# One root chain for the norms of four query tiles, spread back by TensorE

**Trace summary.** One profiled execution on the slowest core, in us unless ns is written; L12 is line 12 of the kernel. 1 busy time (PEld: TensorE's weight loads), 2 busy tenths in 40 slices (PEclk: granted clock), 3 DMA queues, 4 the chain that ended last, 5 costly groups with the idle time before them and its releaser, 6 DMA issues.

```text
span 1134.4 us, 13645 instructions
## 1 busy us (share of the span) xinstructions
PE 1123.2 (99%) x5075; PEld 899.5 (79%) x5075; DVE 570.4 (50%) x787; ACT 437.4 (39%) x682; POOL 106.4 (9%) x146
## 2 busy tenths in 40 slices
PE   8999999999999999999999999999999999999998
PEld 7777678888888888888877774688888888888887
DVE  6678877434434433242565788666433443441321
ACT  5545445323223322131446667644322322332210
POOL 6000000001001000000202211000100100100000
PEclk9999999999999999999999999999999999999999
DMA  6512223323333322322332210122332333322231
GB/s 192 195 56 75 75 64 103 112 93 93 95 106 95 92 93 99 105 94 79 85 94 81 76 37 2 56 93 93 93 111 92 92 94 105 98 91 95 84 124 52
DMA packets 83961, 103.90 MB, mean 92 GB/s; under 512 B 9547, under 2 KB 60432, under 8 KB 83792
## 3 DMA queue, kind: packets, MB, share of 16 engines
q1 hardware_dynamic: 82848, 103.04, 29.2%
q0 software_dynamic: 1056, 0.30, 0.1%
q10 hardware_dynamic: 16, 0.00, 0.0%
HBM read 101.23 MB, written 2.10 MB: 91 GB/s over the span
## 4 chain that ended last, share of the span: by engine, by line
PE 94%; DVE 5%; ACT 1%; issue 1%; ACTq 0%; DVEq 0%
PE ps L1635 29%; PE ps L1637 29%; PE ps L1636 29%; PE ps L1668 2%; PE ps L2023 1%; PE ps L2051 1%; DVE e_pT L1253 1%; DVE o_p L1521 0%; PE ps L2038 0%; DVE w_lo L1084 0%; DVE tiny L1512 0%; PE ps L1756 0%; PE ps L1688 0%; DVE e_sc L1245 0%; DVE acc L1258 0%
## 5 line engine op out<-in xcount | busy, mean ns | idle before, releaser
L1084 DVE TENSOR_TENSOR w_lo<-raw,w_hi 128x1024 fp32r<-128x1024 f32 (+2 forms) x194 | 227.8, 1181 | 425.9 <-ACT w_hi L675 423.1
L675 ACT ACTIVATE w_hi<-raw 128x1024 fp32r<-128x1024 f32 (+2 forms) x194 | 195.7, 1016 | 463.3 <-PE ps L1637 446.1
L1635 PE MATMUL ps<-h_hi,w_hi 128*128 128x512 f32 x928 | 367.3, 396 | 2.2 <-DVE w_lo L1084 1.1
L1637 PE MATMUL ps<-h_hi,w_lo 128*128 128x512 f32 x928 | 361.4, 389 | 0.0
L1636 PE MATMUL ps<-h_lo,w_hi 128*128 128x512 f32 x928 | 361.3, 389 | 0.0
L1635 PEld LDWEIGHTS ps<-h_hi,w_hi 128*128 128x128 f32 x928 | 174.2, 188 | 43.4 <-issue 6.1
L1636 PEld LDWEIGHTS ps<-h_lo,w_hi 128*128 128x128 f32 x928 | 174.3, 188 | 38.3 <-issue 2.6
L1637 PEld LDWEIGHTS ps<-h_hi,w_lo 128*128 128x128 f32 x928 | 174.2, 188 | 36.5
L566 POOL TENSOR_TENSOR ffn_t<-ffn_t,row_scale 128x512 f32<-128x512 f32 x40 | 50.9, 1294 | 641.1 <-ACT ffn_t L853 641.1
L1635 PE MATMUL ps<-w_hi,act_hi 128*128 128x512 f32 x176 | 68.6, 390 | 0.0
L1637 PE MATMUL ps<-w_hi,act_lo 128*128 128x512 f32 x176 | 68.5, 389 | 0.0
(11 more groups left out here) (276 smaller groups left out, 1214.5 us busy)
## 6 DMA issues: line engine op xcount, KB each, us to landing
raw<-in_w_ffn_in SPq DMA_DIRECT2D x88, 512.0 KB, 3.5
raw<-in_w_ffn_out SPq DMA_DIRECT2D x44, 512.0 KB, 3.7
raw<-in_e_w_in SPq DMA_DIRECT2D x18, 512.0 KB, 3.7
raw<-in_o_w_in SPq DMA_DIRECT2D x8, 512.0 KB, 3.6
raw<-in_o_w_out SPq DMA_DIRECT2D x8, 512.0 KB, 3.5
x_tok<-in_x SPq DMA_DIRECT2D x4, 512.0 KB, 4.0
raw<-in_e_w_out SPq DMA_DIRECT2D x8, 256.0 KB, 3.8
raw<-in_e_w_out SPq DMA_DIRECT2D x4, 512.0 KB, 4.0
```

Of the source, the lines that this page charges most:

```text
L675: ins = act.activation(dst, src, ACT.Copy)
L1084: ins = TT(dst, src, high, ALU.subtract)
L1635: MM(dst, st_hi, mv_hi, start=start, stop=False)
L1637: return MM(dst, st_lo, mv_hi, start=False, stop=stop)
```

**Old kernel.**

| | before |
|---|---|
| median of three executions | 1135.97 us |
| profiled execution | 1136.32 us |
| its span | 1134.4 us |
| TensorE matmul busy | 1123.2 us (99%) |
| TensorE weight load busy | 899.5 us (79%) |
| VectorE busy | 570.4 us (50%) |
| ScalarE busy | 437.4 us (39%) |
| share of TensorE in the chain that ended last | 94% |

**Reference program.**

```python
def rmsnorm(x, g):
    xf = x.astype(jnp.float32)
    y = xf * lax.rsqrt(jnp.mean(xf * xf, axis=-1, keepdims=True) + EPS)
    return (y * g.astype(jnp.float32)).astype(x.dtype)
...
h = rmsnorm(x, mix_norm[layer])
z = h @ e_w_in[i]
a_in, a_b, a_c, bq, bk, bv = jnp.split(z, E_SPLITS, axis=-1)
...
    q = rmsnorm(q, q_gain)     # 8 heads of 64
    k = rmsnorm(k, k_gain)     # 2 heads of 64
    ...
    scores = jnp.einsum('bcqkgd,bcskd->bckgqs', qc, kb).astype(jnp.float32) * (B_HEAD_DIM ** -0.5)
```

**Patch.** The four query tiles share one chain. Four matmuls with a stationary of 32 columns write the four tiles' mean squares side by side into bank 6, tile g on partitions 32g to 32g+31, of which 16 belong to each head. One `rms` makes the inverse roots of all four. Four matmuls with a contraction of 32 rows then spread the result over banks 4 to 7 by a selector, and VectorE scales each query tile from its bank. The selector is built once by four matmuls and a copy. The keys' mean moves to bank 7 and ahead of load 7, with the transposes of the values; the spread stands after load 7 and waits for the copy of the values out of bank 5. Numbers of chains after the fourth move down by three, and some semaphores are shared.

```diff
@@ scalar
         for c, scale in ((slice(0, G_OQE), 1.0), (slice(G_OQE, G_OQO + 1), O_SCALE), (slice(G_OQO + 1, N_GAINS), 1.0)):
             act.activation(gains[:, c], ps[:, 7, c], ACT.Copy, scale=scale).then_inc(gains_ready, 1)
+        act.activation(sel[:, :], ps[:, 7, 128:256], ACT.Copy, scale=4.0).then_inc(gains_ready, 1)
         through(5)
         act.wait_ge(e_k_scaled, 1)
         act.activation(sq[:, 0, :], e_k[:, :], ACT.Square).then_inc(e_k_squared, 1)
         rms(M_EQ, ps[:, 6, :], 1)
-        rms(M_EQ + 1, ps[:, 7, :], 1)
         through(6)
-        rms(M_EQ + 2, ps[:, 6, :], 1)
-        rms(M_EQ + 3, ps[:, 7, :], 1)
+        rms(M_EK, ps[:, 7, :], 1)
         through(7)
-        rms(M_EK, ps[:, 4, :], 1)
         act.wait_ge(e_v_turned, 1)
         act.activation(e_v[:, :, :], ps[:, 5, :].rearrange("p (t c) -> p t c", t=QT), ACT.Copy).then_inc(e_v_ready, 1)
@@ vector
-        dve.wait_ge(gains_ready, 3)
-        e_norm(M_EQ, 6, e_q[:, 0, :], G_EQ)
-        e_norm(M_EQ + 1, 7, e_q[:, 1, :], G_EQ)
+        dve.wait_ge(gains_ready, 4)
+        rms(M_EQ, ps[:, 6, :], 1)
         through(6)
-        e_norm(M_EQ + 2, 6, e_q[:, 2, :], G_EQ)
-        e_norm(M_EQ + 3, 7, e_q[:, 3, :], G_EQ)
+        rms(M_EK, ps[:, 7, :], 1)
         through(7)
-        e_norm(M_EK, 4, e_k[:, :], G_EK)
+        dve.wait_ge(rs_spread, 1)
+        dve.sem_inc(rs_used, 1)
+        for j in range(4):
+            STT(out=e_q[:, j, :], in0=ps[:, 4 + j, :], scalar=g_col(G_EQ), in1=e_q[:, j, :], op0=ALU.mult, op1=ALU.mult
+                ).then_inc(e_q_normed, 1)
+        STT(out=e_k[:, :], in0=e_k[:, :], scalar=g_col(G_EK), in1=rs_of(M_EK), op0=ALU.mult, op1=ALU.mult).then_inc(rs_used, 1)
@@ tensor
+        def sums4(bank, weights, tiles):
+
+            for g in range(4):
+                ins = MM(ps[32 * g:32 * g + 32, bank, :], weights[g], tiles[g], start=True, stop=True)
+            ins.then_inc(sums_ready, 1)
+
+        def spread(m, banks):
+
+            pe.wait_ge(rs_ready, m + 1)
+            for g, b in enumerate(banks):
+                ins = MM(ps[:, b, :], sel[32 * g:32 * g + 32, :], rs_of(m)[32 * g:32 * g + 32, :], start=True, stop=True)
+            ins.then_inc(rs_spread, 1)
...
         pe.wait_ge(gain_rows_loaded, 16 * GAIN_DMAS)
+        for g in range(4):
+            MM(ps[32 * g:32 * g + 32, 7, 128:256], ident[:, 48:80], mean64, start=True, stop=True)
         pe.transpose(ps[:, 7, 0:N_GAINS], gain_rows[:, :], ident[0:N_GAINS, 0:N_GAINS]).then_inc(gains_turned, 1)
         e_load(E_KV + 1, 1, 2, plain(256, 2), 4, 4)
         pe.wait_ge(means_loaded, 16)
-        pe.wait_ge(e_q_squared, 1)
-        mean(M_EQ, 6, mean64, yb[:, 0, :])
-        pe.wait_ge(gains_ready, 3)
-        pe.wait_ge(e_q_squared, 2)
-        mean(M_EQ + 1, 7, mean64, yb[:, 1, :])
+        pe.wait_ge(gains_ready, 4)
+        pe.wait_ge(e_q_squared, 4)
+        sums4(6, [mean64[:, 48:80]] * 4, [yb[:, j, :] for j in range(4)])
         pe.wait_ge(e_q_scaled, 4)
         e_load(E_AIN, 0, 4, plain(512, 4), 0)
-        pe.wait_ge(e_q_squared, 4)
-        pe.wait_ge(rs_step, M_EQ + 1)
-        mean(M_EQ + 2, 6, mean64, yb[:, 2, :])
-        pe.wait_ge(rs_step, M_EQ + 2)
-        mean(M_EQ + 3, 7, mean64, yb[:, 3, :])
-        e_load(E_AIN + 1, 1, 4, plain(512, 4), 0)
         pe.wait_ge(e_k_squared, 1)
         pe.wait_ge(e_v_scaled, 1)
-        mean(M_EK, 4, mean64, sq[:, 0, :])
+        mean(M_EK, 7, mean64, sq[:, 0, :])
         for t in range(QT):
             ins = pe.transpose(ps[:, 5, t * P:(t + 1) * P], e_vT[:, t * P:(t + 1) * P], ident)
         ins.then_inc(e_v_turned, 1)
+        e_load(E_AIN + 1, 1, 4, plain(512, 4), 0)
+        pe.wait_ge(e_v_ready, 1)
+        pe.wait_ge(rs_ready, M_EK + 1)
+        spread(M_EQ, (4, 5, 6, 7))
...
         ain(2)
-        pe.wait_ge(rs_used, 5)
-        pe.wait_ge(e_v_ready, 1)
+        pe.wait_ge(e_q_normed, 4)
+        pe.wait_ge(rs_used, 2)
         e_scores(0)
```

More of the change, by code:

```diff
@@ L52 @@
 (M_MIX0, M_EQ, M_EK, M_EB, M_EA, M_FFN0, M_MIX1, M_CQ, M_CKV, M_KR, M_OQ, M_OK, M_OC, M_OD,
- M_FFN1) = (0, 1, 5, 6, 7, 8, 9, 10, 11, 12, 13, 21, 25, 26, 27)
+ M_FFN1) = (0, 1, 2, 3, 4, 5, 6, 7, 8, 9, 10, 18, 22, 23, 24)
 TO_ROW_SCALE = (M_MIX0, M_FFN0, M_MIX1, M_FFN1)
@@ L148, in program @@
     spare = sb("spare", [P, 1])
+    sel = sb("sel", [P, P])
     mask_q = sb("mask_q", [1, P], BF16, 2)
@@ L236, in program @@
     mix0_turned = sem("mix0_turned")
-    warm_zeroed = sem("warm_zeroed")
     warm_ready = sem("warm_ready")
@@ L255, in program @@
     e_q_squared = sem("e_q_squared")
+    e_q_normed = sem("e_q_normed")
     e_k_scaled = sem("e_k_scaled")
@@ L267, in program @@
     ea_scaled = sem("ea_scaled")
-    ea_rs = sem("ea_rs")
     a_scores = sem("a_scores")
@@ L336, in program @@
     oq_turned = sem("oq_turned")
+    rs_spread = sem("rs_spread")
     keys_done = sem("keys_done")
@@ L1162, in normed @@
             dve.sem_inc(rs_used, 1)
-        dve.memset(warm_zero[:, :], 0.0).then_inc(warm_zeroed, 1)
-        dve.wait_ge(warm_zeroed, 1)
+        dve.memset(warm_zero[:, :], 0.0).then_inc(warm_ready, 1)
+        dve.wait_ge(warm_ready, 1)
         TC(warm[:, :], warm_zero[:, :]).then_inc(warm_ready, 1)
@@ L1194, in _ @@
         TT(e_vT[:, :], ps[:, 5, :], row_scale[:, :], ALU.mult).then_inc(e_v_scaled, 1)
-        def e_norm(m, bank, tile, gain):
-            r = rms(m, ps[:, bank, :], 1)
-            STT(out=tile, in0=tile, scalar=g_col(gain), in1=r, op0=ALU.mult, op1=ALU.mult).then_inc(rs_used, 1)
-        dve.wait_ge(gains_ready, 3)
-        e_norm(M_EQ, 6, e_q[:, 0, :], G_EQ)
-        e_norm(M_EQ + 1, 7, e_q[:, 1, :], G_EQ)
+        dve.wait_ge(gains_ready, 4)
+        rms(M_EQ, ps[:, 6, :], 1)
         through(6)
-        e_norm(M_EQ + 2, 6, e_q[:, 2, :], G_EQ)
-        e_norm(M_EQ + 3, 7, e_q[:, 3, :], G_EQ)
+        rms(M_EK, ps[:, 7, :], 1)
         through(7)
-        e_norm(M_EK, 4, e_k[:, :], G_EK)
+        dve.wait_ge(rs_spread, 1)
[4 more added lines that the diff above has]
+        STT(out=e_k[:, :], in0=e_k[:, :], scalar=g_col(G_EK), in1=rs_of(M_EK), op0=ALU.mult, op1=ALU.mult).then_inc(rs_used, 1)
         dve.wait_ge(alibi_loaded, 16)
@@ L1326, in _ @@
         r = rms(M_EA, ea_mean_sq[:, :], 512)
-        TT(r, r, row_scale[:, :], ALU.mult).then_inc(ea_rs, 1)
-        dve.wait_ge(ea_rs, 1)
+        TT(r, r, row_scale[:, :], ALU.mult).then_inc(ea_scaled, 1)
+        dve.wait_ge(ea_scaled, 2)
         normed(conv_y, G_EA, r, 4, ya_normed, ya_hi, ya_lo, ya_hi_ready, ya_lo_ready)
@@ L1673, in warm_up @@
                 MM(ps[:, 2, :], warm[:, 0:P], warm[:, :], start=True, stop=True)
-        pe.wait_ge(warm_ready, 1)
+        pe.wait_ge(warm_ready, 2)
         warm_up(4)
```

**Outcome.** New time over old: 1.0015, so close to no change.

The changed kernel takes 1137.47 us (median of 20 executions, 1137.22 to 1138.73) against 1136.01 us before (20 executions, 1135.54 to 1136.45). The ratio is 1.0015 with a 95% interval of 1.0009 to 1.0021: slower by 1.46 us, clear of the measurement's spread, and still within 0.2%.

What follows compares the result with a forecast made beforehand. TensorE, busy 99% of the span, was taken to bound the kernel. A new wait of 1.84 us less a 1.1 us saving in matmuls gave +0.7 us, 1136.7 us, with a range of 1135.2 to 1139.0.

Steps and rivals of the forecast that it cites:

- The direction of the sum: Whole kernel: the new wait of 1.84 us less 1.1 us of saved TensorE work, +0.7 us, no change to 0.2%.
- the reason: On TensorE: its own work falls by 1.1 us, but a new wait of 1.84 us stands against that.
- the narrow matmuls: Sums 1.0 us, spread 1.0 us, selector 0.4 us on TensorE: 2.4 us in place of 3.48, a gain of 1.1 us.
- The wait's length: TensorE ahead of the spread, waiting for ScalarE's split and copy of the values: 0.20 + 1.06 + 0.58 = 1.84 us.
- The work of TensorE: Norm matmuls of the four query tiles: 2.4 us in place of 3.48, a gain of 1.1 us.
- The sharing itself: Sums and spread on TensorE: quarter matmuls share the array as half-width ones do, estimated at 1.0 us each.
- The rival that the quarter matmuls don't share the array: Sums and spread take 3.48 us each, selector about 0.9 us, kernel 1142.2 us; chance of slower 0.15.
- The work taken off VectorE and ScalarE: Four root chains taken off VectorE and ScalarE lie beside TensorE's path and don't count; no size given.
- The scaling of the query tiles behind the spread: Query scaling after the spread is covered by the third gate load; no time added.

**Why the prediction was right, and which term it sized too small.**

Forecast was 1136.7 us, no change to 0.2%, with a range of 1135.2 to 1139.0; measured were 1137.47 us, +1.46 us. The direction of the sum, the reason and the range held; the loss was twice the 0.7 us forecast. By the traces it is 1.2 us up to the first scores, and 0.46 us of the 0.5 us that this lies over the forecast is one term, the narrow matmuls; the other 0.2 us between the traces and the medians is in no trace here.

**The main cause is one wait of TensorE, 1.80 us, made by the order of two instructions on ScalarE.** The spread, the four matmuls of 32 rows, overwrites bank 5, in which the transposed values stand, so TensorE waits for ScalarE's copy; and ScalarE's copy stands behind the split of weight load 11, which can't start until TensorE has finished the load four before it, load 7 (the second gate load), because the two share a slot. TensorE ends load 7 at 61.25, the split runs from 61.45, the copy from 62.41, the spread starts at 63.05. With the copy put ahead of the split, and nothing else altered, the changed kernel took 1135.48 us in place of 1137.47 us; 1.73 us of that lie between the first norm and the first scores, and the traced execution also started 0.6 us faster, ahead of any changed line. With this wait put into the kernel before, by moving the keys' mean and the transposes ahead of load 7 but leaving its four root chains and full-width matmuls as they were, that kernel took 1138.05 us in place of 1136.09 us, and its first scores came 1.93 us later. The two runs agree from both sides, so the wait is shown to be the cause.

**The wait's length was forecast from the rows of before and held.** Start of the split 0.20 us after TensorE is free, split 1.06, copy 0.58: 1.84 us forecast, 1.80 us in the trace. The rows of before didn't show a wait there, since TensorE went on with the keys' mean, the transposes and load 8; the change moved the first two ahead of load 7, and put the spread, which has to wait for the copy, in their place.

**The work of TensorE fell, but by 0.60 us and not by the 1.1 us forecast: this is the term that missed.** The prediction gave 2.4 us to the narrow matmuls (sums 1.0, spread 1.0, selector 0.4); they take 1.19 + 1.17 + 0.50 = 2.86 us, in place of 3.46 us. The sharing itself was right: with both sets of four issued twice, each place grew by 0.86 and 0.85 us, the time of one full matmul. What was left out is a cost once per place, 0.33 us at the sums and 0.32 us at the spread; the selector's 0.50 us is in keeping with it (four matmuls of 128 columns, at a quarter of 0.86 us, leave 0.29 us), though it was not tried by itself. The trace of before had this price, in rows around the value matmuls that the prediction read only by their own length of 1.94 us. Timeline of TensorE of the kernel before:

```profile
119.94 0.39 PE L1637 MATMUL ps<-h_hi,w_lo 128*128 128x512 f32 x1
...
122.47 0.40 PE L1636 MATMUL ps<-h_lo,w_hi 128*128 128x512 f32 x1
```

Taken from product to product, four half-width matmuls cost 122.47 - 0.23 - 119.94 - 0.23 = 2.07 us, and two full ones 1.74 us: 0.33 us for the place. The prediction set 1.94 us, a row's own length, against 3.48 us, taken from product to product, and by halving it for quarters it halved the price of the place as well: the estimate of 1.0 us left 0.14 us for it.

The Trainium skill, in TensorEngine Tiling (Array Packing), section Key Properties, says that changing the tiling mode drains TensorE; the 0.33 us once per place agree with it, though no row shows the drain itself. In TensorE: Matmul & The Clock Gate, section Measured speedup vs the span model, the Trainium skill gives 3.07 times for four matmuls of 32 rows with 512 columns; here the spread's 1.17 us against 3.46 us for four full ones is 2.96 times, near it.

**The rival that the quarter matmuls don't share the array fell.** It gave 1142.2 us; a set of four took 1.17 or 1.19 us and not 3.48.

**The work taken off VectorE and ScalarE was worth nothing that shows, as forecast.** VectorE is busy 4.4 us less and ScalarE 3.4 us less, and the kernel is slower; with the wait removed, the 0.51 us gained between the first norm and the first scores is no more than the 0.60 us that TensorE saves itself. The scaling of the query tiles behind the spread was said to be covered by load 8, and it is: the four scalings end at 67.10 and the keys' at 67.75, and load 8 ends near 69.7. The timeline of VectorE of the changed kernel:

```profile
64.37 2.73 DVE L1203 SCALAR_TENSOR_TENSOR e_q<-ps,gains,e_q 128x512 f32<-128x512 f32 x4 [0.54 <-PE ps L1678]
67.01 0.74 DVE L1205 SCALAR_TENSOR_TENSOR e_k<-e_k,gains,rs 128x512 f32<-128x512 f32 x1
```

**The clock plays no part in the traces.** The granted clock around the wait is 1.00, the level of 2.4 GHz, after as before. Busy times of the stretch from 41 to 70 us, of the kernel before and then of the changed kernel (TensorE, weight load, VectorE, ScalarE, GpSimd), then the granted clock, the DMA share and GB/s:

```profile
41.00:70.00 29.00, 29.00 (x132) 21.94 (x131) 19.54 (x27) 15.77 (x26) 0.00 (x0) 1.00 0.37 110
41.00:70.00 29.00, 27.37 (x133) 19.82 (x133) 15.16 (x20) 11.09 (x20) 0.00 (x0) 1.00 0.37 110
```

TensorE is busy for all of the 29.00 us before and for 27.37 us after: the missing 1.63 us are the row of the wait.

**What to carry to other kernels.**

When TensorE is the bound, a change that saves work on other engines is worth only what TensorE gains itself, and a bank that TensorE will overwrite makes its reader part of TensorE's path: look at what stands ahead of that reader in its own engine's order, above all a load split that waits for TensorE in turn. Here moving one copy ahead of one split was worth 1.7 us in the stretch (2.0 us between the medians), more than the whole saving in matmuls. Packing four quarter matmuls pays against full ones only after a price once per place, 0.3 us here; gather the narrow matmuls in few places.

**What the runs showed of the hardware that was not expected.**

Four fp32 matmuls of 32 columns, each with a moving tile of its own, share the array as fully as four of 32 rows do: each further set of four took 0.86 and 0.85 us with 512 moving columns. The price comes once for each stretch of narrow matmuls between full ones: 0.33 us at the sums and 0.32 us at the spread, shown by issuing each set twice, and by subtraction alone 0.29 us at the selector and 0.33 us at the value matmuls of the kernel before; how it splits between going over and coming back was not tried.
